# Dilated attention on eight cores: queries, probabilities and sums kept by residue of the token number

**Profiler page.** How to read it: one execution, slowest core, us unless ns; L and a number is a source line. 1 busy time by engine, 2 the same in 40 slices (tenths; PEclk the granted TensorE clock), 3 DMA queues, 4 the chain that set the end, 5 groups by cost and what they waited for, 6 DMA issues and landing times.

```text
span 1115.7 us, 19397 instructions; the slowest of 8 cores (1105.2 to 1115.7 us)
## 1 busy us (share of the span) xinstructions
PE 998.0 (89%) x6320; PEld 540.6 (48%) x6320; DVE 529.4 (47%) x909; ACT 452.9 (41%) x791; POOL 221.1 (20%) x240
## 2 busy tenths in 40 slices
PE   1569998999999899988799979999899989899996
PEld 1334444455544343434465435666666656544442
DVE  2556312555566470168514765455545554523333
ACT  2444222444445222344312225666666666711111
POOL 1123201221143570022202530111112111100000
PEclk9989999999999899989899999999999999999998
DMA  9998012243354259800791943598979995534431
GB/s 216 201 205 168 31 57 84 89 147 109 110 153 141 80 86 207 174 3 1 115 180 19 130 70 70 101 165 159 167 138 165 178 171 116 109 120 166 155 127 52
DMA packets 105760, 137.68 MB, mean 123 GB/s; under 512 B 42416, under 2 KB 88752, under 8 KB 100240
## 3 DMA queue, kind: packets, MB, share of 16 engines
q0 software_dynamic: 45136, 55.62, 33.4%
q1 hardware_dynamic: 51248, 67.12, 20.8%
q10 hardware_dynamic: 9280, 13.70, 3.6%
HBM read 165.44 MB, written 26.54 MB: 172 GB/s over the span
## 4 chain that ended last, share of the span: by engine, by line
PE 66%; DMA 11%; DVE 7%; ACT 7%; issue 6%; ACTq 1%; POOL 0%; DVEq 0%; SPq 0%; POOLq 0%
PE ps L635 31%; PE ps L767 11%; PE ps L711 6%; DMA arena<-w_in 5%; PE ps L681 5%; PE ps L633 5%; PE ps L698 4%; DMA arena<-vscr 2%; DMA vscr<-arena 2%; PE ps L619 1%; ACT arena L867 1%; PE ps L645 1%; DVE arena L972 1%; DMA arena<-b_s 1%; DVE arena L988 1%
## 5 line engine op out<-in xcount | busy, mean ns | idle before, releaser
L635 PE MATMUL ps<-arena 128*128 128x512 bf16 (+1 forms) x2176 | 496.9, 386 | 31.0 <-DMA arena<-w_in 10.3
L635 PEld LDWEIGHTS ps<-arena 128*128 128x128 bf16 (+1 forms) x2176 | 210.1, 99 | 282.1 <-issue 53.4
L1165 POOL TENSOR_TENSOR arena<-arena 128x512 f32<-128x512 f32 (+1 forms) x68 | 101.3, 1489 | 310.9 <-ACT arena L809 309.2
L711 PE MATMUL ps<-arena 128*128 128x344 bf16 (+1 forms) x768 | 145.0, 317 | 1.6 <-DVE arena L1104 1.0
L867 ACT ACTIVATE arena<-ps 128x512 bf16<-128x512 f32 x160 | 93.9, 593 | 98.1 <-PE ps L681 95.7
L767 PE MATMUL ps<-arena 128*128 128x512 bf16 (+1 forms) x576 | 125.9, 382 | 5.0 <-DVE arena L1108 5.0
L958 DVE TENSOR_TENSOR arena<-arena 128x256 f32<-128x256 f32 (+1 forms) x68 | 67.9, 999 | 121.0 <-ACT arena L809 119.6
L1058 DVE TENSOR_TENSOR arena<-arena 128x512 bf16<-128x512 bf16 x160 | 67.4, 423 | 114.1 <-ACT arena L867 113.3
L681 PE MATMUL ps<-arena 128*128 128x128 bf16 (+2 forms) x296 | 101.7, 426 | 7.1 <-DVE arena L1030 3.7
L711 PEld LDWEIGHTS ps<-arena 128*128 128x128 bf16 x768 | 75.7, 102 | 52.5 <-issue 13.3
L796 ACT ACTIVATE arena<-ps 128x512 bf16<-128x512 bf16 (+1 forms) x68 | 39.0, 574 | 151.9 <-PE ps L645 148.6
(11 more groups left out here) (107 smaller groups left out, 857.7 us busy)
## 6 DMA issues: line engine op xcount, KB each, us to landing
arena<-w_in POOLq DMA_DIRECT2D x10, 2048.0 KB, 24.4
arena<-x_halo SPq DMA_DIRECT2D x16, 1024.0 KB, 8.7
arena<-x_own SPq DMA_DIRECT2D x16, 1024.0 KB, 6.5
vscr<-arena ACTq DMA_DIRECT2D x48, 192.0 KB, 2.2
arena<-w_in POOLq DMA_DIRECT2D x8, 1024.0 KB, 16.9
arena<-ckt POOLq DMA_DIRECT2D x16, 512.0 KB, 7.8
arena<-cvt POOLq DMA_DIRECT2D x16, 512.0 KB, 8.0
y_own<-arena SPq DMA_DIRECT2D x8, 1024.0 KB, 4.4
```

The costliest lines, as they stand in the source:

```text
L635: ins = E.matmul(out=nbank(k)[0:nt, :], lhsT=xnT[:, j, t0:t0 + nt], rhs=W[:, j, :], start=(j == 0), stop=(j == 15))
L711: ins = E.matmul(out=gbank(g), lhsT=WG[w % 3][:, j, cs:cs + 128], rhs=xnT[:, j, t0:t0 + nt], start=(j == 0), stop=(j == 15))
L1165: E.tensor_tensor(out=rt_.rearrange("p (h f) -> p h f", h=8)[0:nt], in0=raw_.rearrange("p (h f) -> p h f", h=8)[0:nt], in1=C, op=ALU.mult) ...
```

**Old kernel.**

| what | value |
|---|---|
| median of 3 runs (range) | 1114.93 us (1112.08 to 1218.64) |
| profiled execution, its span | 1117.22 us, 1115.7 us |
| PE, DVE, ACT, POOL busy | 89%, 47%, 41%, 20% of the span |
| L681 (QK), L698 (PV), L711 (G) matmuls, busy | 101.7, 83.9, 145.0 us |
| QK matmuls, first and last start | 669.6 and 963.9 us |
| weight loads of QK, min, median, max | 95, 146, 209 ns |
| copy of XY, VectorE (L1054) and ScalarE (L873) | 1224 and 1007 ns |
| copy of a pair's queries into QZ (L1048) | 422 ns, two a pair |
| PV, 8 matmuls of 64 columns: unit 0, unit 4, start to next start | 0.41, 0.24 us |

**Task.**

```python
DILATIONS = ((128, 1), (512, 4), (2048, 16))
...
for window, d in DILATIONS:
    # tokens regrouped by residue modulo d, blocks of 128 in each residue
    qb, kb, vb = to_res(q), to_res(k), to_res(v)
...
    s = jnp.einsum('brnqhk,brnshk->brnhqs', qb, kcat) * scale
    band = (dist >= 0) & (dist <= span)
...
    p, lse = _softmax_lse(s, mask)
    o = jnp.einsum('brnhqs,brnshk->brnqhk', p, vcat)
...
return _combine(outs, lses)
```

**Patch.** QZ holds the queries in the order (parity of the token, residue modulo 16 within the parity, number within the residue); so do the columns of probabilities and of XY. A unit's queries are then runs of 64, 32, 16 or 8 neighbours, and so are its places in XY. The keys are read as before. The masks' columns are permuted on the host. The copies into QZ read with a stride of 16 tokens, and the copies out of XY read with a stride of 64 words, so that XYc has the order of before.

```diff
--- before.py
+++ after.py
@@ -569,36 +569,66 @@
             kind, c, t0, nt = GTILES[g]
             return GPIECES.index((kind, c // 2 * 2)), 128 * (c % 2)
 
+        def by_residue(a):
+
+            return a.rearrange("p (i r z) -> p z r i", r=8, z=2)
+
+        def keys(hp, k0, step):
+            return KT[:, hp, sl(k0, 128, step)]
+
+        def queries(hp, r, i0, n):
+
+            v = QZ[hp % 2].rearrange("p e (r i) -> p e r i", r=16)
+            return v[:, :, r, i0:i0 + n]
+
+        def places(e, r, i0, n):
+            return XY[:, e].rearrange("p (r i) -> p r i", r=16)[:, r, i0:i0 + n]
+
+        def rq(r):
+
+            return 8 * (r % 2) + r // 2
+
         def unit_scores(u):
+
+            hp, i = u // 20, u % 20
+            every = slice(0, 16)
+            if i < 4:
+                return [(keys(hp, 4 * i + s, 16), queries(hp, slice(rq(4 * i + s), rq(4 * i + s) + 1), 0, 64), 128 * s, 64) for s in range(4)]
+            if i == 4:
+                return [(keys(hp, 1920, 1), queries(hp, every, 0, 8), 0, 128), (keys(hp, 2944, 1), queries(hp, every, 56, 8), 256, 128)]
+            if i < 12:
+                m = i - 5
+                return [(keys(hp, 2048 + 128 * m, 1), queries(hp, every, 8 * m, 16), 0, 256)]
+            r = i % 4
+            four = sl(rq(r), 4, 2)
+            if i < 16:
+                return [(keys(hp, 2048 + r, 4), queries(hp, four, 0, 64), 0, 256)]
+            return [(keys(hp, 2560 + r, 4), queries(hp, four, 32, 32), 0, 128), (keys(hp, 1536 + r, 4), queries(hp, four, 0, 32), 256, 128)]
+
+        def unit_values(u, e):
 
             i = u % 20
             if i < 4:
-                return [(sl(4 * i + s, 128, 16), sl(4 * i + s, 64, 16), 128 * s, 64) for s in range(4)]
+                return [(4 * i + s, slice(128 * s + 64 * e, 128 * s + 64 * e + 64), places(e, slice(rq(4 * i + s), rq(4 * i + s) + 1), 0, 64)) for s in range(4)]
+            half = [slice(0, 8), slice(8, 16)]
             if i == 4:
-                return [(slice(1920, 2048), slice(0, 128), 0, 128), (slice(2944, 3072), slice(896, 1024), 256, 128)]
+                return [(v, slice(c + 128 * e + 64 * par, c + 128 * e + 64 * par + 64), places(e, half[par], i0, 8)) for (v, c, i0) in ((16, 0, 0), (24, 256, 56)) for par in range(2)]
             if i < 12:
                 m = i - 5
-                return [(slice(2048 + 128 * m, 2176 + 128 * m), slice(128 * m, 128 * m + 256), 0, 256)]
+                return [(17 + m, slice(256 * e + 128 * par, 256 * e + 128 * par + 128), places(e, half[par], 8 * m, 16)) for par in range(2)]
             r = i % 4
+            four = sl(rq(r), 4, 2)
             if i < 16:
-                return [(sl(2048 + r, 128, 4), sl(r, 256, 4), 0, 256)]
-            return [(sl(2560 + r, 128, 4), sl(512 + r, 128, 4), 0, 128), (sl(1536 + r, 128, 4), sl(r, 128, 4), 256, 128)]
-
-        def unit_values(u, e):
-
-            i = u % 20
-            if i < 4:
-                return [(4 * i + s, slice(128 * s + 64 * e, 128 * s + 64 * e + 64), sl((s % 2) * 512 + (4 * i + s) // 2, 64, 8)) for s in range(4)]
-            if i == 4:
-                return [(v, sl(c + 128 * e + par, 64, 2), slice(512 * par + o, 512 * par + o + 64)) for (v, c, o) in ((16, 0, 0), (24, 256, 448)) for par in range(2)]
-            if i < 12:
-                m = i - 5
-                return [(17 + m, sl(256 * e + par, 128, 2), slice(512 * par + 64 * m, 512 * par + 64 * m + 128)) for par in range(2)]
-            r = i % 4
-            c = (r % 2) * 512 + r // 2
-            if i < 16:
-                return [(29 + r, slice(256 * e, 256 * e + 256), sl(c, 256, 2))]
-            return [(33 + r, slice(128 * e, 128 * e + 128), sl(c + 256, 128, 2)), (25 + r, slice(256 + 128 * e, 384 + 128 * e), sl(c, 128, 2))]
+                return [(29 + r, slice(256 * e, 256 * e + 256), places(e, four, 0, 64))]
+            return [(33 + r, slice(128 * e, 128 * e + 128), places(e, four, 32, 32)), (25 + r, slice(256 + 128 * e, 384 + 128 * e), places(e, four, 0, 32))]
+
+        def by_token(a):
+
+            return a.rearrange("p (z i r) -> p z i r", z=2, r=8)
+
+        def by_number(a):
+
+            return a.rearrange("p (z r i) -> p z i r", z=2, r=8)
 
         def unit_mask(u):
             i = u % 20
@@ -677,8 +707,8 @@
                     n = SLOT_OF['QK', u]
                     if n >= 2:
                         E.wait_ge(s_exp, n - 1)
-                    for kt, qs, c, nq in unit_scores(u):
-                        ins = E.matmul(out=ps_unit(u)[:, c:c + 2 * nq].rearrange("p (e q) -> p e q", e=2), lhsT=KT[:, hp, kt], rhs=QZ[hp % 2][:, :, qs], start=True, stop=True)
+                    for ks, qs, c, nq in unit_scores(u):
+                        ins = E.matmul(out=ps_unit(u)[:, c:c + 2 * nq].rearrange("p (e r i) -> p e r i", e=2, i=qs.shape[3]), lhsT=ks, rhs=qs, start=True, stop=True)
                     ins.then_inc(s_qk, 1)
                 elif ev[0] == 'PV':
                     u = ev[1]
@@ -694,8 +724,8 @@
                         E.wait_ge(s_vin[2], 48 * (hp + 1))
                     E.wait_ge(s_pt, u + 1)
                     for e in range(2):
-                        for n, (vt, pc, oc) in enumerate(unit_values(u, e)):
-                            ins = E.matmul(out=XY[:, e, oc], lhsT=Vt[:, vt, 64 * e:64 * e + 128], rhs=PTf[u % 3][:, pc], start=(u % 20 == 0 and n < 2), stop=False, skip_group_check=True)
+                        for n, (vt, pc, to) in enumerate(unit_values(u, e)):
+                            ins = E.matmul(out=to, lhsT=Vt[:, vt, 64 * e:64 * e + 128], rhs=PTf[u % 3][:, pc].rearrange("p (r i) -> p r i", i=to.shape[2]), start=(u % 20 == 0 and n < 2), stop=False, skip_group_check=True)
                     ins.then_inc(s_pv, 1)
                 elif ev[0] == 'G':
                     g, j0, j1 = ev[1], ev[2], ev[3]
@@ -870,7 +900,7 @@
                     E.wait_ge(s_pv, 20 * (hp + 1))
                     if hp >= 1:
                         E.wait_ge(s_fm, 4 * hp)
-                    E.activation(out=XYc[0], in_=XY[:, 0, :], func=AF.Copy).then_inc(s_xc, 1)
+                    E.activation(out=by_token(XYc[0]), in_=by_number(XY[:, 0, :]), func=AF.Copy).then_inc(s_xc, 1)
                 elif ev[0] == 'FIN' and ev[2] == 0:
                     hp = ev[1]
                     E.wait_ge(s_xc, hp + 1)
@@ -1027,7 +1057,7 @@
             E.memset(QZ[0][64:128, 0], 0.0).then_inc(s_qz, 1)
             E.memset(QZ[0][0:64, 1], 0.0).then_inc(s_qz, 1)
             for h in range(2):
-                E.tensor_copy(out=QZ[0][64 * h:64 * h + 64, h], in_=QTA[64 * h:64 * h + 64, 0, 0:1024]).then_inc(s_qzc, 1)
+                E.tensor_copy(out=QZ[0][64 * h:64 * h + 64, h].rearrange("p (z r i) -> p z r i", z=2, r=8), in_=by_residue(QTA[64 * h:64 * h + 64, 0, 0:1024])).then_inc(s_qzc, 1)
             E.memset(KTsP.rearrange("p h t -> p (h t)"), 0.0).then_inc(s_qs, 1)
             E.wait_ge(s_qs, 2)
             for b in range(4):
@@ -1045,13 +1075,13 @@
                     else:
                         E.wait_ge(s_qk, SLOT_OF['QK', 20 * hp - 21] + 1)
                     for e in range(2):
-                        E.tensor_copy(out=QZ[hp % 2][64 * e:64 * e + 64, e], in_=QTA[64 * e:64 * e + 64, hp, 0:1024]).then_inc(s_qzc, 1)
+                        E.tensor_copy(out=QZ[hp % 2][64 * e:64 * e + 64, e].rearrange("p (z r i) -> p z r i", z=2, r=8), in_=by_residue(QTA[64 * e:64 * e + 64, hp, 0:1024])).then_inc(s_qzc, 1)
                 elif ev[0] == 'XC':
                     hp = ev[1]
                     E.wait_ge(s_pv, 20 * (hp + 1))
                     if hp >= 1:
                         E.wait_ge(s_fm, 4 * hp)
-                    E.tensor_copy(out=XYc[1], in_=XY[:, 1, :]).then_inc(s_yc, 1)
+                    E.tensor_copy(out=by_token(XYc[1]), in_=by_number(XY[:, 1, :])).then_inc(s_yc, 1)
                 elif ev[0] == 'QK':
                     u = ev[1]
                     E.wait_ge(s_exp, SLOT_OF['QK', u] + 1)
@@ -1368,7 +1398,15 @@
     near = prev * float(valid[1920])
     far = prev[:, 0:64] * valid[16 * i][:, None]
     own = cur + cur * same
-    mt = np.concatenate([far] * 8 + [near, near, cur, cur] + [cur, prev] * 2 + [own, prev + same] * 2 + [own, own, near, near], axis=1)
+    def order(n):
+
+        return np.arange(n).reshape(n // 16, 8, 2).transpose(2, 1, 0).reshape(-1)
+
+    def order4(n):
+        return np.arange(n).reshape(n // 4, 4).T.reshape(-1)
+    o1, o2, o4, o8 = order(128), order(256), order4(128), order4(256)
+    mt = np.concatenate([far] * 8 + [near[:, o1]] * 2 + [cur[:, o1]] * 2 + [np.concatenate([cur, prev], axis=1)[:, o2]] * 2 +
+                        [np.concatenate([own, prev + same], axis=1)[:, o8]] * 2 + [own[:, o4]] * 2 + [near[:, o4]] * 2, axis=1)
     return tab.reshape(128, -1), np.ascontiguousarray(mt.astype(np.float32))
```

**Predicted.** The prediction took TensorE's own instructions to set the pace in the attention stretch. From 1115 us it took 40 saved, added 10 lost and 1 for copies, giving 1086; it predicted 1085 us, 8 in 10 between 1069 and 1105.

**Outcome.** New time over old: 0.9891, so faster.

| | before | after |
|---|---|---|
| median (range) | 1115.56 us (1112.08 to 1218.64) | 1102.66 us (1100.76 to 1104.6) |
| ratio, 95% interval | 1 | 0.9891 [0.9878, 0.9904] |
| spans of the eight cores | 1105.2 to 1115.7 us | 1081.6 to 1103.0 us |

The change makes the kernel 1.1% faster, 13 us by the medians (12 by the ratio), where 30 were forecast. The 1218.64 us belongs to a disturbed run, and the ratio leaves such runs out.

A forecast was written before the change was run, and what follows sets the result against it.

The forecast's parts named there:

- TensorE sets the pace, and the stride of the columns sets its work.: Attention stretch, 669 to 968 us: TensorE busy 34.9 of 37 us, so its savings come nearly whole off the time.
- The forecast summed 40 us: TensorE's attention units: contiguous queries and sums save 5.0 us a head pair, 40 us over eight pairs.
- Scores of dilation 4: Eight of a pair's 20 units: each saves 0.22 us in scores and 0.18 in values, 3.2 us a pair.
- Dilation-1 units save nothing and lose nothing.: Eight units of a pair: their runs of 16 stay at full rate, so no saving.
- The rival, that short runs cost as much as a stride: Dilation-1 scores 0.22 to 0.43 us, values as much worse, 27 us; copies 9 us; about 1122 us; no separate chance given.
- Far scores save only 0.3 us, since the keys stay 16 apart.: Four far units a pair: 0.3 us saved in scores, 0.16 in values, 1.8 us a pair.
- I count a quarter lost, 10 us.: TensorE's saving: 10 us lost to less idle ScalarE and VectorE, their unshortened round, and DMA's same bytes in less time.
- Copies.: Reordering copies out of PSUM hold the next pair's values, 1 us in all; VectorE's query copies get slower, off the path.

The follow-up runs named there:

- the trace with short gates: Changed kernel without the seven later V loads, two of ScalarE's three operations per gate tile done on 8 columns: 1077.42 us, ratio 0.9618.

**Why the direction was right and the time wrong.**

The forecast was 1085 us, in a range of 1069 to 1105; the kernel took 1102.66 us, at the upper end of the range and with under half of the gain: 13 us where 30 were forecast. It came out within 2% of the kernel before, to which the forecast had given 0.23. The main cause: the change makes TensorE's work in the attention stage some 45 us shorter, and most of that comes back as waits, because the stage now asks for its data and for the other engines' results sooner than they come. On the slowest core TensorE was busy 43.4 us less and idle 33.9 us more. The largest single piece is the load of V (the values of a head pair, read back from memory for each pair): with its later loads left out, the changed kernel took 1091.74 us, 11 us less, and the kernel before did not change.

- **TensorE sets the pace, and the stride of the columns sets its work.** Right as to the work. The forecast summed 40 us; the windows show 43.4 us less on core 1 and 46.3 (279.6 to 233.3) on core 4. Scores of dilation 4 went from 0.45 to 0.22 us and their values from 0.39 to 0.21. That its instructions set the pace held before the change; after it, the waits count as well.
- **Dilation-1 units save nothing and lose nothing.** Right: 0.22 us for 512 columns of scores before and after, though the queries are now runs of 16. The rival, that short runs cost as much as a stride, did not come.
- **Far scores save only 0.3 us, since the keys stay 16 apart.** Mis-sized: four of them fell from 0.95 to 0.26 us, 0.7 less, in 32 far units some 12 us more than was summed. Keys read with that stride as weights hid behind the matmuls; the moving queries had the whole cost. So by the starts of its instructions TensorE was to save some 53 us; its busy time fell by 43 to 46. Why the two differ was not taken apart.
- **"I count a quarter lost, 10 us."** This is the step that failed. On the slowest core 33.9 of 43.4 us were lost, about three quarters. I had named the right losses, but taken their size from nothing. The DMA share of the stage was 0.79 already and its bytes stayed; in 280 us it became 0.87, and stretches reached 1.02. V has one buffer, refilled between its last use in one pair and its first in the next. When the pair got shorter, that time did too.
  - *V loads, about 11 us of the time.* With the seven later loads of V left out the changed kernel took 1091.74 us (ratio 0.9792), while the kernel before didn't move by that (0.9994). With V loaded and the sampled tokens' cache loads mostly left out it took the same, 1091.98 us, and nothing waited for V. So the loads are late because the DMA engines are shared and full, and after a stall TensorE ran at a lower granted clock (0.68 in the 5 us behind one), at which the same matmul took 0.41 us in place of 0.22. These 11 us are most of the 17 between the forecast and the measured gain.
  - *Rounds through ScalarE and VectorE, about 22 us of the stage.* Without the V loads TensorE was busy 46.0 us less than before and idle 22.1 us more (51.0 against 28.9), so nearly half was lost even then. A unit's scores go to ScalarE, then to VectorE, and come back as probabilities, and these steps kept their length while TensorE's part got shorter. With 23 to 24 us of ScalarE's gate work taken out of both kernels, the change was worth 28.7 us of stage in place of 23.9. That gives some 5 of the 22 to ScalarE's gate work. The other 17 are not shown run by run: in the trace with short gates the waits left are for mask products (8.7 us), for the gates' products (6.8) and for the copies of the sums at a pair's end (4.6 and 2.6), and no run took those apart.
- **Copies.** The copies of the sums out of PSUM did not slow down (1221 ns against 1224), where the forecast had 1 us for them. The query copies on VectorE did (422 to 1086 ns); with them in the old order the kernel took 1099.44 us, so they cost 3 to 4 us where the forecast put them off the path. The first two are on it: TensorE waits 5.0 us for them before its first scores, 3.7 with the old copies.

**What to carry to other kernels.**

Work taken off the busiest engine is worth its length only as far as the next limits lie below it: before counting a gain, divide each other resource's busy time, DMA's share among them, by the shorter stage, and look for single buffers whose refill must fit between last and next use. Here a DMA share of 0.79 in a stage that was to lose 10% of its length was the warning, and more so its densest stretches: in the kernel before, core 1 already had 0.95 from 795 to 815 us. And give the time of the slowest core: here late loads held one core for 12.9 us and two others not at all, and the slowest one is the metric.

**What was not expected of the hardware.**

- **A stride in the moving columns costs by its width.** With bf16 queries at full clock, 512 columns in sequence took 0.22 us, 4 elements apart 0.45 us, and 128 columns 16 elements apart 0.24 us each (0.95 / 4), where the same columns now take 0.065 (0.26 / 4). Probabilities 2 elements apart cost next to nothing (0.24 us for 512 columns with that stride, 0.21 to 0.24 without). The Trainium skill, page "SBUF — State Buffer", section "Door 1: The DMA port swizzle", tells of lines of 16 bytes in which neighbouring accesses are cheap. The stride of 2 and that of 16 agree; at 4, with two elements to a line, the page's text has the full rate and the measured time is double, and the measurement decides.
- **Gaps between runs cost nothing.** Sums written in runs of 16 words, 64 words apart, took 0.21 to 0.24 us for 512 columns, where one run took 0.24 (with probabilities 2 apart); every second word took 0.39. The same section says that any PSUM pattern that isn't contiguous slows a matmul a lot; that holds here for single words and not for runs.
- **Full DMA engines reach back to the queue that issues.** Three DMA instructions of SyncE took 11.12 us in place of 1.84, at a DMA share of 1.02. With the cache loads left out, no such group took over 3.42 us on any core, where the changed kernel has up to 11.48. The kernel before shows it too, ahead of the stage: one load of V took 11.81 us to issue at 540.92, at a share of 1.11 from 535 to 552 us.
- **VectorE and ScalarE read PSUM words 64 apart as fast as neighbours** (1221 and 1020 ns for 1024 words, against 1224 and 1024), while VectorE's bf16 copy from SBUF, 16 elements apart, took 2.6 times as long (1086 against 422 ns).
